# Memory keys and values of the cross attention made in another place of the first tile, and weight copies kept over five tiles

**Trace summary.** One profiled execution on the slowest core, in us unless ns is written; L12 is line 12 of the kernel. 1 busy time (PEld: TensorE's weight loads), 2 busy tenths in 40 slices (PEclk: granted clock), 3 DMA queues, 4 the chain that ended last, 5 costly groups with the idle time before them and its releaser, 6 DMA issues.

```text
span 4292.9 us, 64707 instructions; the slowest of 8 cores (4263.2 to 4292.9 us)
## 1 busy us (share of the span) xinstructions
PE 3858.4 (90%) x21331; PEld 1835.4 (43%) x21612; DVE 1660.9 (39%) x2638; ACT 2350.4 (55%) x4040; POOL 139.5 (3%) x190
## 2 busy tenths in 40 slices
PE   7678889789988998989999899998999989999898
PEld 3333333434434443444435444354443544445543
DVE  3344333543335432354333543325433144332343
ACT  4355433654457543765438644396543975438763
POOL 0100001000010000000000000000000000000000
PEclk9879999799998999989999899998999989999899
DMA  9756987178850774114630246302463014631043
GB/s 178 148 96 133 195 202 165 29 170 191 223 152 22 202 208 156 60 53 155 196 131 33 71 149 200 129 18 79 142 200 124 24 41 159 196 130 40 2 139 122
DMA packets 105952, 542.98 MB, mean 126 GB/s; under 512 B 10272, under 2 KB 11552, under 8 KB 69536
## 3 DMA queue, kind: packets, MB, share of 16 engines
q1 hardware_dynamic: 88064, 428.41, 30.6%
q0 software_dynamic: 17568, 110.40, 15.8%
HBM read 578.92 MB, written 70.25 MB: 151 GB/s over the span
## 4 chain that ended last, share of the span: by engine, by line
PE 71%; DMA 8%; ACT 7%; DVE 7%; issue 6%; SPq 1%; ACTq 0%; DVEq 0%; another core or an unknown queue 0%; POOL 0%; POOLq 0%
PE psall L609 23%; PE psall L623 14%; PE psall L842 7%; PE psall L704 5%; PE psall L721 4%; PE psall L656 4%; DMA wring<-scr 3%; PE psall L854 3%; PE psall L865 2%; DMA wring<-wall 2%; PE psall L653 2%; ACT ftmp L901 2%; PE psall L768 2%; PE psall L782 2%; ACT ftmp L903 2%
## 5 line engine op out<-in xcount | busy, mean ns | idle before, releaser
L609 PE MATMUL psall<-hT,wring 128*128 128x512 bf16 x5520 | 1259.5, 386 | 71.7 <-DMA wring<-scr 34.8
L609 PEld LDWEIGHTS psall<-hT,wring 128*128 128x128 bf16 x5632 | 555.8, 99 | 772.1 <-issue 132.1
L623 PE MATMUL psall<-U,wring 128*128 128x512 bf16 x2768 | 626.3, 380 | 3.6 <-DMA wring<-wall 0.8
L1177 DVE TENSOR_TENSOR ftmp<-ftmp,psall 128x512 f32<-128x512 f32 x352 | 242.2, 688 | 733.9 <-ACT ftmp L970 733.9
L965 ACT ACTIVATE ftmp<-psall 128x512 f32<-128x512 f32 x352 | 210.2, 597 | 554.3 <-PE psall L609 554.3
L933 ACT ACTIVATE U<-x_sb 128x512 bf16<-128x512 f32 x192 | 120.8, 629 | 638.7 <-DVE x_sb L1190 525.6
L623 PEld LDWEIGHTS psall<-U,wring 128*128 128x128 bf16 x2816 | 276.0, 98 | 334.5 <-issue 3.6
L842 PE MATMUL psall<-hT,wring 128*128 128x512 bf16 x1504 | 351.8, 389 | 16.2 <-DMA wring<-wall 9.0
L656 PE MATMUL psall<-hT,wring 128*128 128x512 bf16 x1256 | 327.0, 398 | 27.0 <-DVE hT L1169 18.3
L1040 ACT ACTIVATE U<-psall 128x512 bf16<-128x512 f32 (+3 forms) x644 | 321.3, 674 | 32.6 <-PE psall L724 21.5
L721 PE MATMUL psall<-U,akT 64*128 64x512 bf16 (+3 forms) x1152 | 264.8, 383 | 52.5 <-DVE U L1215 18.9
(11 more groups left out here) (120 smaller groups left out, 3857.5 us busy)
## 6 DMA issues: line engine op xcount, KB each, us to landing
wring<-scr SPq DMA_DIRECT2D x187, 1024.0 KB, 5.5
wring<-scr SPq DMA_DIRECT2D x95, 704.0 KB, 4.2
wring<-wall POOLq DMA_DIRECT2D x63, 1024.0 KB, 13.9
wring<-scr SPq DMA_DIRECT2D x72, 768.0 KB, 4.5
scr<-wring SPq DMA_DIRECT2D x31, 1024.0 KB, 13.0
wring<-wall POOLq DMA_DIRECT2D x33, 704.0 KB, 8.9
wring<-wall POOLq DMA_DIRECT2D x24, 768.0 KB, 8.8
x_sb<-xT SPq DMA_DIRECT2D x16, 1024.0 KB, 12.7
```

The lines of the kernel that those rows point to most:

```text
L609: mm = e.matmul(ps[b][:, :], Wv(i, ((2 * (fc % 2) + part) * 8 + kc) * 128, 128), hT[:, kc, :], start=(kc == 0), stop=(kc == 7))
L623: mm = e.matmul(ps[b][:, :], Wv(i, fc * 128, 128), hid(fc), start=(fc == 0), stop=(fc == NFC - 1))
L1177: e.tensor_tensor(out=sg, in0=sg, in1=bank_of(kg)[:, :], op=ALU.mult).then_inc(*release(kg))
```

**Timings so far.**

| | before |
|---|---|
| time, median of 3 runs | 4694.59 us (4287.61 to 4810.71) |
| profiled execution: time | 4294.4 us |
| profiled execution: span of the slowest core | 4292.9 us |
| cores in that execution | 4263.2 to 4292.9 us |
| PE / ACT / DVE busy | 90% / 55% / 39% of the span |
| mean granted TensorE clock | 0.931 |
| moved by DMA | 542.98 MB, mean 126 GB/s |

**Reference program.**

```python
def memory_attention(q, mk, mv):
    sc = jnp.einsum('bshd,bmhd->bhsm', q, mk).astype(jnp.float32) * (d ** -0.5)
    p = jax.nn.softmax(sc, axis=-1)
    return jnp.einsum('bhsm,bmhd->bshd', p.astype(mv.dtype), mv).reshape(b, s, h * d)

# per layer, x is (8, 4096, 1024), mem is (8, 256, 1024), all float32
x = x + 0.5 * swiglu(rmsnorm(x, ffn1_norm), ffn1_wg, ffn1_wu, ffn1_wd)
h = rmsnorm(x, mix_norm)
aq, ak, av, bq, bk, bv, cq = jnp.split(h @ w_in, [...], axis=-1)
o_a = diff_attention(...)                  # 4 heads, chunk-causal, RoPE, QK norm
o_b = chunk_band_attention(..., b_rel_bias)  # own chunk and 8 before, relative bias
mk, mv = jnp.split(rmsnorm(mem, mem_norm) @ w_mem_kv, 2, axis=-1)
mk = rmsnorm(mk.reshape(b, m, 4, 128), c_k_norm)
o_c = memory_attention(rmsnorm(cq, c_q_norm), mk, mv)
gates = sigmoid(h @ w_gate + b_gate)
y = sum over the three branches of gates_n * (o_n @ w_branch_n)
x = x + y @ w_out
x = x + 0.5 * swiglu(rmsnorm(x, ffn2_norm), ffn2_wg, ffn2_wu, ffn2_wd)
return rmsnorm(x, final_norm)
```

**Patch.** The place of the memory rows in the ring moves from behind the first down projection to ahead of its fourth unit (`ffn1_dn3`); their squares, mean and normed rows are made at units 4 and 5 of the down projection, the squares in `qn` and `sqh`, the normed rows in `etmp`. The weights for memory keys and values stand in the ring ahead of `in_ak`, and the keys and values are made between the down projection and the projections, with the keys' statistics two steps behind. The bias table is loaded with `gate0`, masked after the first head of attention A, and exponentiated in its last two heads. The home tile of a unit is its number modulo 5, no longer modulo 3.

```diff
         for nm in per_tile:
+            if t == 0 and nm == "ffn1_dn3":
+                stream.append((t, "mem"))
             if t == 0 and nm == "in_ak":
-                stream.append((t, "mem"))
+                stream += [(t, "mk"), (t, "mv")]
             stream.append((t, nm))
-            if t == 0 and nm == "in_cq":
-                stream += [(t, "mk"), (t, "mv")]
     place = {u: i for i, u in enumerate(stream)}
...
 
-        return UIDX[nm] % 3
+        return UIDX[nm] % 5
 
...
     memx = wring[:, i_mem % NSLOT, :].bitcast(F32).rearrange("p (k s) -> p k s", k=8)
-    memh = U[:, 16:20, :].rearrange("p a (b s) -> p (a b) s", b=2)
-    memsq = U[:, 20:24, :].rearrange("p a (b s) -> p (a b) s", b=2)
+    memh = etmp[:, 0:4, :].rearrange("p a (b s) -> p (a b) s", b=2)
+    memsq = [w[:, :, :].rearrange("p a (b s) -> p (a b) s", b=2) for w in (qn, sqh)]
 
...
             key = ("ms",)
-            pos[0] += 1
             q.wait_ge(*vacant(key, b))
...
                 q.wait_ge(*at("msq", kc // 4))
-                mm = e.matmul(ps[b][:, 0:NMEM], C(CM_INV1024), memsq[:, kc, :], start=(kc == 0), stop=(kc == 7))
+                mm = e.matmul(ps[b][:, 0:NMEM], C(CM_INV1024), memsq[kc // 4][:, kc % 4, :], start=(kc == 0), stop=(kc == 7))
             mm.then_inc(*filled(key))
         def memory():
-            nb = Rotation(range(8))
-            i = unit("mk")
-            for h in range(4):
-                key = ("mk", h)
-                q.wait_ge(*vacant(key, b := nb.take()))
-                for kc in range(8):
-                    q.wait_ge(*at("mh", kc))
-                    mm = e.matmul(ps[b][:, 0:NMEM], Wv(i, (h * 8 + kc) * 128, 128), memh[:, kc, :],
-                                  start=(kc == 0), stop=(kc == 7))
-                mm.then_inc(*filled(key))
-                key = ("mkst", h)
-                q.wait_ge(*vacant(key, b := nb.take()))
-                q.wait_ge(*at("mksq", h))
-                e.matmul(ps[b][:, 0:NMEM], C(CM_C128), sqh[:, h % 2, 0:NMEM], start=True, stop=True).then_inc(*filled(key))
+            nb = Rotation(range(6))
+            i, iv = unit("mk"), unit("mv")
+            for step in range(6):
+                if step < 4:
+                    key = ("mk", step)
+                    q.wait_ge(*vacant(key, b := nb.take()))
+                    for kc in range(8):
+                        q.wait_ge(*at("mh", kc))
+                        mm = e.matmul(ps[b][:, 0:NMEM], Wv(i, (step * 8 + kc) * 128, 128), memh[:, kc, :],
+                                      start=(kc == 0), stop=(kc == 7))
+                    mm.then_inc(*filled(key))
+                else:
+                    key = ("mv", step - 4)
+                    q.wait_ge(*vacant(key, b := nb.take()))
+                    for kc in range(8):
+                        mm = e.matmul(ps[b][:, :], memh[:, kc, (step - 4) * 128:(step - 3) * 128], Wv(iv, kc * 512, 512),
+                                      start=(kc == 0), stop=(kc == 7))
+                    mm.then_inc(*filled(key))
+                if step >= 2:
+                    h = step - 2
+                    key = ("mkst", h)
+                    q.wait_ge(*vacant(key, b := nb.take()))
+                    q.wait_ge(*at("mksq", h))
+                    e.matmul(ps[b][:, 0:NMEM], C(CM_C128), sqh[:, h % 2, 0:NMEM], start=True, stop=True).then_inc(*filled(key))
             unit_end[i] = ("mk", 3)
-            i = unit("mv")
-            for mb in range(2):
-                key = ("mv", mb)
-                q.wait_ge(*vacant(key, b := nb.take()))
-                for kc in range(8):
-                    mm = e.matmul(ps[b][:, :], memh[:, kc, mb * 128:(mb + 1) * 128], Wv(i, kc * 512, 512),
-                                  start=(kc == 0), stop=(kc == 7))
-                mm.then_inc(*filled(key))
-            unit_end[i] = ("mv", 1)
+            unit_end[iv] = ("mv", 1)
 
...
             for dc in range(8):
+                if t == 0 and f == 1 and dc == 3:
+                    pos[0] += 1
                 i = unit(f"ffn{f}_dn{dc}")
...
                     stat_mm(t, n_out, dc - 1, U[:, 22 + (dc - 1) % 2, :])
+                if t == 0 and f == 1 and dc == 4:
+                    memory_norm(6)
                 if f == 2 and t + 1 < NT and dc in (0, 2):
...
             slot = {}
-            if t == 0:
-                memory_norm(nb.take())
             for step in range(len(JOBS) + 2):
...
             ffn(t, 1)
-            projections(t)
             if t == 0:
                 memory()
+            projections(t)
             tails, nb = [], Rotation((3, 4, 5, 6, 7))
...
             for g in range(2):
-                e.activation(out=memsq[:, 4 * g:4 * g + 4, :], in_=memx[:, 4 * g:4 * g + 4, :],
+                e.activation(out=memsq[g], in_=memx[:, 4 * g:4 * g + 4, :],
                              func=AF.Square, scale=1.0).then_inc(*sig("msq", g))
         def memory():
-            for h in range(4):
-                key = ("mk", h)
-                q.wait_ge(*full(key))
-                e.activation(out=sqh[:, h % 2, 0:NMEM], in_=bank_of(key)[:, 0:NMEM], func=AF.Square,
-                             scale=1.0).then_inc(*sig("mksq", h))
-                q.wait_ge(*full(("mkst", h)))
-                q.wait_ge(*released(("mk", h - 2) if h >= 2 else ("pj", 0, FM[h - 2])))
-                rstd(ftmp[:, h % 2, 0:NMEM], bank_of(("mkst", h))[:, 0:NMEM], ("mkst", h), "mkr", h)
+            for step in range(5):
+                if step < 4:
+                    h = step
+                    q.wait_ge(*full(("mk", h)))
+                    if h >= 2:
+                        q.wait_ge(*full(("mkst", h - 2)))
+                    e.activation(out=sqh[:, h % 2, 0:NMEM], in_=bank_of(("mk", h))[:, 0:NMEM], func=AF.Square,
+                                 scale=1.0).then_inc(*sig("mksq", h))
+                if step >= 1:
+                    h = step - 1
+                    q.wait_ge(*full(("mkst", h)))
+                    if h >= 2:
+                        q.wait_ge(*released(("mk", h - 2)))
+                    rstd(ftmp[:, h % 2, 0:NMEM], bank_of(("mkst", h))[:, 0:NMEM], ("mkst", h), "mkr", h)
             for mb in range(2):
...
             for dc in range(8):
+                if t == 0 and f == 1 and dc == 4:
+                    memory_square()
+                if t == 0 and f == 1 and dc == 5:
+                    memory_norm()
                 x_square(t, n, dc, ("dn", t, f, dc))
...
             for step in range(len(JOBS) + 1):
-                if t == 0 and step == 1:
-                    memory_norm()
                 if step < len(JOBS):
...
                     key = ("pj", t, step)
-                    if t == 0 and nm in TOKEN_MAJOR:
-                        hb = 4 * TOKEN_MAJOR.index(nm) + ci
-                        q.wait_ge(*at("btmask", 1))
-                        bexp = e.activation(out=BT[:, hb, :], in_=BT[:, hb, :], func=AF.Exp, scale=1.0)
-                        if hb == 7:
-                            bexp.then_inc(*sig("btexp"))
                     q.wait_ge(*full(key))
...
                     tick(tails)
+                    if t == 0 and h >= 2:
+                        hb = 4 * h - 8 + j
+                        q.wait_ge(*at("btmask", 1))
+                        bexp = e.activation(out=BT[:, hb, :], in_=BT[:, hb, :], func=AF.Exp, scale=1.0)
+                        if hb == 7:
+                            bexp.then_inc(*sig("btexp"))
                 while tails:
...
             if t == 0:
-                memory_square()
+                memory()
             projections(t)
-            if t == 0:
-                memory()
             tails = []
...
                                        op0=ALU.mult, op1=ALU.add).then_inc(*release(key))
+                if t == 0 and f == 1 and dc == 5:
+                    memory_norm()
                 if f == 2 and t + 1 < NT and 3 <= dc <= 5:
...
             for step in range(len(JOBS) + 2):
-                if t == 0 and step == 2:
-                    mask_bias()
-                if t == 0 and step == 5:
-                    memory_norm()
                 if step - 1 in FM:
...
                     tick(tails)
+                if t == 0 and h == 0:
+                    mask_bias()
                 g = a_tail(t, h)
...
             ffn(t, 1)
-            projections(t)
             if t == 0:
                 memory()
+            projections(t)
             tails = []
...
             k = i - NSLOT
-            if k >= 0 and stream[k][1] == "mem" or t > 0 and stream[k][1] == "in_ak":
+            if k >= 0 and stream[k][1] == "in_ak":
                 rope(stream[k][0], "ak")
...
             load(i)
-            if (t, nm) == (0, "mem"):
+            if (t, nm) == (0, "gate0"):
                 e.dma_start(out=BT[:, :, :], in_=btab_d).then_inc(*dsig("bt"))
 
```

**Estimate beforehand.** The prediction took TensorE to bound the kernel nearly everywhere, with DMA full beside it in the first tile. Its terms, 7 + 13 + 3 - 5 = 18 us off 4294.4 us, gave 4276 us, range 4250 to 4306 us.

**Effect.** Run time went up by 0.76%.

| | before | after |
|---|---|---|
| time, median of 5 runs | 4287.61 us | 4317.15 us |
| ratio of the times, after to before | | 1.0076, 95% interval 1.0050 to 1.0103 |
| profiled execution: span of the slowest core | 4292.9 us | 4315.5 us |
| spans of the eight cores, mean | 4282.0 us | 4303.4 us |

The change makes the kernel slower by 0.8%, clear of its interval. Ratios here are of executions in which both dies ran at their usual granted clock (0.93 to 0.94); the first three runs of before, with a median of 4694.59 us, hold two in which one did not, and for the one profile of such an execution the cores of the other die, 0 to 3, are given.

A forecast was written before the change was run, and what follows sets the result against it.

The forecast's parts named there:

- The copies' price in the later tiles: Tiles 2 to 4: more casts, at twice the engine time per MB, with DMA half idle; 5 us charged.
- The first tile as a whole: First tile: 7 us before the projections, 13 us behind them and 3 us from fewer stores, all won.
- the stretch from the down projection's start to the projections' start: First tile: memory rows loaded earlier, so projections start near 174 us, not 181.7; 7 us won.
- The wait at unit 6: First down projection: unit 6 needs the memory rows' slot, then a cast; TensorE stands some 14 us.
- Keys and values: Memory keys and values, between first down projection and projections: about 8 us, filling the norm's gap.
- The projections with what stood behind them: First tile: memory keys and values, 243.9 to 257.0 us, leave the path behind the projections; 13 us won.
- the bias table's exponentials: Moved to attention A, where ScalarE was said to have room; about 0 us.
- fewer stores in the first tile: A fifth of the units stored in place of a third, easing the gates and the unit 6 stall; 3 us won.
- Two gains that were one: First tile: 7 us for memory rows loaded earlier and 3 us for fewer stores, added as separate terms.
- the gap that the memory moves were to close: Between first down projection and projections: TensorE waits 26.3 us for the memory rows' squares; that wait goes, 7 us net won.
- The way to the other side: Late memory rows hold up the down projection 20 us more, casts of tiles 3 and 4 cost 15; about 4311 us.

**Why the prediction was wrong.**

The forecast was 4276 us, 18 us less than before, in a range up to 4306; the kernel took 4317.15 us and was 0.8% slower than before. The main cause of the measured outcome: reading weights as float32 and casting them in tiles 1 to 4, where it falls together with the tile's burst of output store, new rows and rotary tables. The first tile won 20.5 us (mean of the cores), and tiles 1 to 4 lost 42.2. Of that the first up projection has 35.6: it grew from 91.9, 86.0, 77.9 and 78.6 us to 102.7, 89.6, 92.1 and 85.6. With only five weight units of that stage taken out of the casts it took 79.6, 79.7, 77.5 and 79.5 us, and the kernel was faster than before, ratio 0.987 (0.983 to 0.991). With five units of the same size taken out elsewhere it stayed at 104.7, 91.0, 92.6 and 86.2. Both of these runs took the casts of five units away together with their late stores (those in tiles 1 to 4); how the loss divides between the two is told in the points below.

Step by step:

- **The copies' price in the later tiles (the step that failed).** I charged 5 us for more casts in tiles 2 to 4, since DMA is half idle there and a cast MB costs twice the engine time of another. That was a mean over a tile; the measured price of tiles 1 to 4 was 42 us. I had also left out tile 1, in which 47 casts were issued (38 before), and which lost 9.2. The DMA engines are nearly idle in attention and full behind the start of a tile: in tile 3 their share was 0.02 in attention, and 0.92 and 1.00 in the first two stretches of 20 us. The cast is dear just there. In tile 3 the load of weights that took longest behind the burst landed 26.7 us after its issue with two casts beside it (mean of the eight cores), and 16.5 us in the kernel before, which has no casts there; the longest wait of TensorE in that stage was 13.5 us against 1.5. The change put back alone in either direction says the same: the copies alone in the old kernel made it slower, ratio 1.0051 (1.0028 to 1.0073), and the memory work alone left it where it was, 0.9994 (0.9979 to 1.0008).
- **Casts or stores.** Extra casts without late stores brought 12.6 of the 14.2 us that the first up projection lost in tile 3, but 2.5 of 7.0 in tile 4, and 17.7 of the 29.1 us that these two tiles lost as a whole. Extra stores without casts brought none of it (0.7 us less than before). The 11 us that are left need casts and stores together; how is not shown.
- **Tile 1 has a second link.** There a unit was cast and stored inside the burst, and the load that wanted its slot had to wait for the store. The chain of the changed kernel in tile 1 (start, length, what):

```profile
577.10 18.84 SPq L1452
...
602.61 27.07 DMA scr<-wring
629.79 6.22 DMA wring<-scr
```

  The store took 27.07 us to land, and TensorE stood 21.1 us, the longest wait of the kernel (mean of the cores 23.2, before 11.2). With still more casts in this tile, but the stores left on their old units, the longest wait was 9.4 us and the first up projection grew by 5.2 us, not 10.8. No run took this store away by itself; that it matters is read from the chain and from this comparison.
- **The first tile as a whole (near in its sum, by luck: its parts were wrong).** I forecast 23 us won in it, and it won 20.5, of which some 7 can be chance: two runs that execute the same first tile as before took 563.1 and 561.8 us in it, against 568.7. The parts: the stretch from the down projection's start to the projections' start was to shrink by 7 us and grew by 7.1 (70.2 to 77.3, mean of the cores). The wait at unit 6 came as forecast, 12.7 us for 14. But the weights for keys and values were cast in the same batch. The keys' had landed at 164.7 us, with the end of the down projection, but the program waits for both units before the first key matmul, and the values' landed only at 172.3. Keys and values then took 15 us, from 172.6 to 187.6, not 8: the stretch from 172 to 180 us, with the key matmuls, had a mean granted clock of 0.62, the value matmuls waited 0.8 and 1.9 us for VectorE to write normed keys, and the projections 1.8 us for ScalarE to copy the values. The projections with what stood behind them shrank by 15.9 us (13 forecast). Attention grew by 3.5 us with the bias table's exponentials in it (0 forecast). The rest of the gain, 15.7 us, lies in stages for which I forecast next to nothing: 8.9 in the second down projection (54.0 to 45.1 us; 51.5 and 49.8 in the two runs with the old first tile), 3.3 and 1.9 in the first and second up projections, 1.6 in the gates. And fewer stores in the first tile were worth not 3 us but 10.2 with the memory moves in (558.4 to 548.2 us, mean of the cores) and 20 to 30 without them (560.3 to 570.1 against 540.0, cores 0 to 3).
- **Two gains that were one.** About half of the gap that the memory moves were to close, 14 of 26.3 us, was made by the stores. With the copies alone the memory rows landed in 28.9 us, not 42.8, and on cores 0 to 3 the first tile took 540.0 us, against 546.1 with the memory moves as well and 570.1 before. Beside the other part the memory moves won nothing in the first tile.
- **The way to the other side.** I named rows that land late (20 us) and 15 us for the extra casts of tiles 3 and 4, 4311 us. The rows were not late: they landed 7.7 us after their issue and were squared at 130 us. The two tiles lost 29.1 us. That 4311 lies near the measured time is luck; the sign came from the copies, and the late rows never happened.
- **The gates of tiles 3 and 4** lost 6.2 and 1.5 us. In them a gate unit and the branch unit behind it were cast together, 10.4 us to landing, and TensorE had a stretch of 17 us at a mean granted clock of 0.80 (columns as in the stretches above: start and end, length, busy times of five engines, clock, DMA share, GB/s):

```profile
1918.00:1935.00 17.00, 13.59 (x52) 5.36 (x51) 3.67 (x6) 9.07 (x14) 0.00 (x0) 0.80 0.76 186
```

  Neither the extra casts alone (64.5 us in tile 3) nor the stores alone (63.6) brought this loss. In tile 2 of the run with extra casts, where many units were stored too, the gates grew by 7.5 us (64.5 to 72.0); what of the meeting of the two does it was not settled.

The load that is held up is issued by SyncE, the casts by GpSimd. The Trainium skill, "DMA: Bandwidth & Descriptors", section "Issuing engines are not separate DMA queues", says that transfers started by either run on the same 16 engines and interleave. The traces agree: a load took 26.7 us to land with two casts beside it, 16.5 without.

**What to carry to other kernels.**

A transfer's price is set by what it meets: before charging "DMA is half idle", read the DMA share in stretches of 20 us around the moment at which the new transfers would be issued, and look for the tile's own loads and stores there. When a rule such as a number modulo five spreads work, check which of it falls under that burst, and exempt it; here five units in 59 turned a loss of 0.8% into a gain of 0.7% by the mean spans and 1.3% by the timed ratio. When a change has two parts, ask whether both close the same gap. And where a program takes its units in order, ask which matmul waits for which load: here TensorE stood 5.8 us ahead of the keys for weights that only the values use.

**What the runs showed of the hardware.**

Behind the tile's burst in tile 3 the DMA engines were equally busy with and without casts (0.99 to 1.04 against 0.96 to 1.02, by cores), but moved 237 GB/s with two casts and 326 and 339 without, means of the eight cores (bytes on the chip's side, casts counted as bf16). Over the whole span the cast queue moved 163.82 MB in 23.0% of the engines' time, 7.1 MB for each per cent, and the other 375.00 MB in 25.8%, 14.5 MB for each. So here the busy share did not tell how much more would fit.

A wait of TensorE cost a little more than its length. In tile 3 TensorE stood from 1620.4 to 1632.9 us; the granted clock was at its lower level (1.2 GHz) from 1625.4 to 1635.6, so 2.8 us of that fell on the matmuls behind the wait, some of which took up to 635 ns where 380 is the rule.
